# Who adds up the activations at the second feed-forward's entrance: GpSimd in place of VectorE

## What was changed

The four terms of the second feed-forward are formed by GpSimd, which has done its sums for the second layer norm by then. It waits for both halves of `y` and for the matmuls of the output projection, then forms the four in a row. The first feed-forward's terms stay on VectorE, and the low halves of all terms as well.

```diff
-TERM_SUM = ({("U", 1, 0): 0, ("U", 2, 0): 1, ("U", 3, 0): 2, ("U", 0, 1): 3},
-            {("U", 3, 0): 0, ("U", 0, 1): 1, ("U", 1, 1): 2, ("U", 2, 1): 3})
+TERM_SUM = {("U", 1, 0): 0, ("U", 2, 0): 1, ("U", 3, 0): 2, ("U", 0, 1): 3}
...
             all_norm_sums(1)
+
+            def second_term(i):
+
+                if i in (1, 3):
+                    pool.wait_ge(term_sum, 4 + (1 if i == 1 else 2))
+                low, high = ([y[:, h * HK:(h + 1) * HK, tok(c)] for c in range(2)] for h in range(2))
+                first, second = ((low[1], low[0]), (high[1], terms[0]), (high[1], low[1]), (high[0], terms[1]))[i]
+                pool.tensor_tensor(terms[i], first, second, ALU.subtract).then_inc(term_sum, 1)
+
+            for c in range(2):
+                pool.wait_ge(aff_done[c], 2 * KD)
+                pool.wait_ge(mm_done[c], FFN2_BASE)
+            for i in range(4):
+                second_term(i)
             all_norm_sums(2)
...
-            def term(li, i):
...
-                else:
-                    for c in range(2):
-                        dve.wait_ge(aff_done[c], 2 * KD)
-                        dve.wait_ge(mm_done[c], FFN2_BASE)
...
                 dve.tensor_tensor(terms[i], first, second, ALU.subtract).then_inc(term_sum, 1)
...
-                        if step in TERM_SUM[li]:
-                            term(li, TERM_SUM[li][step])
+                        if l == 0 and step in TERM_SUM:
+                            term(TERM_SUM[step])
```

More of the change, by code:

```diff
@@ L1116, in weight_sum, with term @@
                 ins.then_inc(sum_done, 1)
-            def term(li, i):
[L1120 to L1125, removed]
-                else:
-                    for c in range(2):
-                        dve.wait_ge(aff_done[c], 2 * KD)
-                        dve.wait_ge(mm_done[c], FFN2_BASE)
+            def term(i):
+                for j in range(len(X_PARTS)):
+                    dve.wait_ge(x_in[j], 16)
                 if i in (1, 3):
-                    dve.wait_ge(term_sum, 4 * li + (1 if i == 1 else 2))
-                first, second = ((part(0, 1), part(0, 0)), (part(1, 1), terms[0]), (part(1, 1), part(0, 1)),
-                                 (part(1, 0), terms[1]))[i]
+                    dve.wait_ge(term_sum, 1 if i == 1 else 2)
+                low, high = ([xin[c][:, h * HK:(h + 1) * HK, :] for c in range(2)] for h in range(2))
+                first, second = ((low[1], low[0]), (high[1], terms[0]), (high[1], low[1]), (high[0], terms[1]))[i]
                 dve.tensor_tensor(terms[i], first, second, ALU.subtract).then_inc(term_sum, 1)
```

## The computation

```python
h1 = layer_norm(ALPHA * x  + 0.5 * swiglu(x,  ffn1_w1, ffn1_w3, ffn1_w2), ln1_g, ln1_b)
h2 = layer_norm(ALPHA * h1 + mixer(h1), ln2_g, ln2_b)
y  = layer_norm(ALPHA * h2 + 0.5 * swiglu(h2, ffn2_w1, ffn2_w3, ffn2_w2), ln3_g, ln3_b)

def swiglu(x, w1, w3, w2):
    return (jax.nn.silu(x @ w1) * (x @ w3)) @ w2
```

## Baseline

| what | value |
|---|---|
| time, median of 3 runs (lowest to highest) | 1083.22 us (1082.34 to 1084.2) |
| profiled execution | 1080.31 us, span 1078.5 us |
| TensorE busy | 1047.1 us, 97% |
| VectorE busy | 811.7 us, 75% |
| ScalarE busy | 477.9 us, 44% |
| GpSimd busy | 120.8 us, 11% |
| mean granted TensorE clock | 0.992 |
| TensorE idle before products 6, 7 and 4 of the second feed-forward's first pair | 1.68, 2.73 and 2.38 us |

### Its profile

How to read it: one execution, slowest core, us unless ns; L and a number is a source line. 1 busy time by engine, 2 the same in 40 slices (tenths; PEclk the granted TensorE clock), 3 DMA queues, 4 the chain that set the end, 5 groups by cost and what they waited for, 6 DMA issues and landing times.

```text
span 1078.5 us, 20812 instructions
## 1 busy us (share of the span) xinstructions
PE 1047.1 (97%) x8197; PEld 1028.9 (95%) x8197; DVE 811.7 (75%) x1335; ACT 477.9 (44%) x846; POOL 120.8 (11%) x126
## 2 busy tenths in 40 slices
PE   8999999999999999999999999979999999999995
PEld 8999999999998989998899999979999999999994
DVE  6994999549986776976545576898589964799665
ACT  5543555225554333474542253645355532455423
POOL 2000000000002438400000024300000000000043
PEclk9999999999999999999999999999999999999998
DMA  9333423213234132211122250112332232232302
GB/s 321 111 103 112 138 85 115 101 60 118 85 111 137 59 120 98 69 60 30 60 89 80 98 186 31 40 59 91 106 99 101 96 118 79 79 118 79 118 1 84
DMA packets 60065, 103.71 MB, mean 96 GB/s; under 512 B 6648, under 2 KB 19256, under 8 KB 59944
## 3 DMA queue, kind: packets, MB, share of 16 engines
q1 hardware_dynamic: 58656, 97.94, 27.0%
q0 software_dynamic: 1312, 4.44, 1.2%
HBM read 99.86 MB, written 3.68 MB: 96 GB/s over the span
## 4 chain that ended last, share of the span: by engine, by line
PE 83%; DVE 8%; issue 3%; ACT 2%; POOL 1%; DMA 1%; SPq 1%; DVEq 0%; POOLq 0%; ACTq 0%
PE psum L1622 14%; PE psum L1624 14%; PE psum L1623 14%; PE psum L1696 13%; PE psum L1697 12%; PE psum L1698 12%; DVE y L1265 1%; DVE t_op L1139 1%; DVE ring_lo L1091 1%; POOL p L663 1%; DMA raw<-in_ffn_up 1%; DVE t L1134 1%; DVE stat L1270 1%; PE psum L1831 1%; PE psum L1847 1%
## 5 line engine op out<-in xcount | busy, mean ns | idle before, releaser
L1696 PE MATMUL psum<-t_op,ring_hi 128*128 128x272 f32 x640 | 184.2, 288 | 7.1 <-issue 4.1
L1698 PE MATMUL psum<-t_op,ring_lo 128*128 128x272 f32 x640 | 184.8, 289 | 0.0
L1697 PE MATMUL psum<-t_op,ring_hi 128*128 128x272 f32 x640 | 184.0, 288 | 0.0
L1084 DVE TENSOR_TENSOR ring_lo<-raw,ring_hi 128x1024 fp32r<-128x1024 f32 (+2 forms) x87 | 97.1, 1117 | 98.2 <-ACT ring_hi L767 97.9
L1622 PE MATMUL psum<-act_hi,ring_hi 128*128 128x272 f32 x512 | 149.9, 293 | 4.4 <-DVE ring_lo L1324 2.0
L1624 PE MATMUL psum<-act_hi,ring_lo 128*128 128x272 f32 x512 | 147.9, 289 | 0.0
L1622 PE MATMUL psum<-hid,ring_hi 128*128 128x272 f32 x512 | 147.4, 288 | 0.0
L1623 PE MATMUL psum<-act_lo,ring_hi 128*128 128x272 f32 x512 | 147.4, 288 | 0.0
L1623 PE MATMUL psum<-hid,ring_hi 128*128 128x272 f32 x512 | 147.0, 287 | 0.0
L1624 PE MATMUL psum<-hid,ring_lo 128*128 128x272 f32 x512 | 146.8, 287 | 0.0
L787 ACT ACTIVATE ring_hi<-sums 128x512 fp32r<-128x512 f32 x160 | 99.6, 629 | 102.9 <-PE psum L1698 67.5
(11 more groups left out here) (253 smaller groups left out, 2562.5 us busy)
## 6 DMA issues: line engine op xcount, KB each, us to landing
raw<-in_ffn_up SPq DMA_DIRECT2D x175, 256.0 KB, 2.9
raw<-in_ffn_down SPq DMA_DIRECT2D x64, 256.0 KB, 2.9
raw<-in_mix_wide SPq DMA_DIRECT2D x52, 256.0 KB, 2.8
raw<-in_ffn_down SPq DMA_DIRECT2D x32, 192.0 KB, 2.4
raw<-in_mix_proj SPq DMA_DIRECT2D x32, 128.0 KB, 2.1
raw<-in_w_out SPq DMA_DIRECT2D x16, 256.0 KB, 2.9
y<-in_x SPq DMA_DIRECT2D x2, 1088.0 KB, 12.9
xin<-in_x SPq DMA_DIRECT2D x3, 544.0 KB, 7.3
```

What stands on the lines that cost most here:

```text
L1084: dve.tensor_tensor(lo[:, 0:kn, :], raw[:, n % RAWS, 0:kn, :], hi[:, 0:kn, :], ALU.subtract) \
L1696: pe.matmul(o, w[0][:, k, :], x[0], start=k == 0, stop=False)
L1697: pe.matmul(o, w[0][:, k, :], x[1], start=False, stop=False)
L1698: ins = pe.matmul(o, w[1][:, k, :], x[0], start=False, stop=k == HK - 1)
```

## Forecast, written ahead of the run

The prediction took VectorE as the bound at the second feed-forward's entrance, with TensorE waiting. 4.8 us plus 0.7 for the clock less 0.2 for handovers gave 5.3 us saved: 1077.9 us, between 1075.2 and 1081.2 us.

## On the chip

The kernel needs nearly the same time, 0.35% more.

The kernel became slower: 1085.86 us (median of 12 runs, 1084.0 to 1087.2) against 1082.28 us before (median of 12 runs, 1079.2 to 1084.2). The ratio is 1.0035, 95% interval 1.0026 to 1.0044, which is 2.8 to 4.8 us.

A forecast was written before the change was run, and what follows sets the result against it.

The forecast's parts named there:

- handovers between the engines: Second feed-forward's entrance: passing work between engines was to cost 0.2 us of the gain.
- VectorE as the bound, and the 4.8 us taken from it: Second feed-forward's entrance: TensorE waits for gapless VectorE; removing four subtractions, about 1.20 us each, saves some 4.8 us.
- GpSimd's work as free for VectorE: Second feed-forward's entrance: GpSimd need only deliver terms in time; the sum counts no loss on VectorE's other instructions.
- GpSimd's speed: Second feed-forward's entrance: 2.1 to 4.0 us per 1,088-element term; at 4.0 us only 2.5 us are left.
- The prediction's worry, that the engines slow each other: Entrance: shared memory reads slow both engines, 6.4 us a term, fourth ready at 725 us, kernel ends near 1089 us.
- The clock's return: TensorE's granted clock, 0.72 from 721 to 727 us, costs about 1.7 us; shorter waits return 0.7 us.
- upper bound of 4.0 us a term: GpSimd's slowest addition, 2.47 us, scaled per element to 1,088; fourth term then ready near 716 us.

## Looking back

### Why the prediction was wrong

The forecast was 1077.9 us, some 5 us faster (4.8 us taken off VectorE, 0.7 us for TensorE's clock, less 0.2 us for handovers between the engines); measured were 1085.86 us, 3.6 us slower. No run tells the handovers apart. Point by point:

**VectorE as the bound, and the 4.8 us taken from it: right.** The prediction read that VectorE works without a gap at the entrance while TensorE waits, and that four subtractions, 1.20 us each, are on the path. With the four subtractions left out on every engine, product 4, the last at the entrance to wait for VectorE, started 4.81 us sooner and the kernel took 1077.55 us against 1082.26 us.

**GpSimd's work as free for VectorE: the step that failed.** The prediction took 4.8 us from VectorE and asked of GpSimd only whether the terms come in time; its sum has no term for what GpSimd's work does to VectorE's other instructions. The main cause of the slowdown is that GpSimd's subtractions stop VectorE. While one ran, a cast or a low half on VectorE, whose inputs all lie in SBUF, did not get on; it ended 0.2 to 0.3 us after GpSimd's instruction. Two casts and two low halves at the entrance took 9.50 us in place of 1.48 us, so 8.0 us were lost where 4.8 us had been won. With nearly the same GpSimd work (1,056 columns in place of 1,088) added beside an unchanged VectorE, and its output unused, the kernel took 1090.08 us against 1082.26 us. The two parts, measured one by one, are -4.7 and +7.8 us; their sum, +3.1 us, lies within the measured 2.8 to 4.8 us.

The Trainium skill, in "SBUF — State Buffer", section "SBUF: two separate sides", says that VectorE and GpSimd have one pair of ports in common, which is "an exclusive lock, not a bandwidth split", and that it is held for the whole instruction. The traces agree: with each GpSimd subtraction cut in four, the longest cast fell from 2.17 to 0.91 us. The same section counts among VectorE's instructions concerned those with two inputs in SBUF; the traces agree here too, in that the gated product, with one input in PSUM, took 0.44 us inside a GpSimd subtraction. The cast has one input, in SBUF, and was held as well (2.17 us in place of 0.30).

**GpSimd's speed: right within its range.** The prediction set 2.1 to 4.0 us for a term; it was 2.55 to 2.74 us, and the last term was ready 13 us before VectorE came to its low half. The prediction's worry, that the engines slow each other, was priced on GpSimd's side alone, as late terms after 6.4 us each. The cost came on the other side. The Trainium skill, in "GPSIMD Engine Reference", section "Engine selection", puts GpSimd at about twice VectorE's time for two inputs; the trace agrees, with 2.6 against 1.20 us. At that ratio, work moved from a full VectorE costs it more than it sheds, as long as GpSimd runs beside instructions that it holds up.

**The clock's return: not seen.** The prediction counted 0.7 us for a granted clock that would stay up with shorter waits. The windows over the first 12 us from the start of product 4, before and with the subtractions left out, are alike:

```profile
721.55:733.55 12.00, 12.00 (x83) 12.00 (x84) 11.67 (x20) 4.95 (x9) 0.00 (x0) 0.86 0.25 89
```

```profile
717.23:729.23 12.00, 12.00 (x83) 12.00 (x84) 11.67 (x20) 4.97 (x9) 0.00 (x0) 0.86 0.27 89
```

The granted clock is 0.86 in both, with 83 matmuls in both. After the change it is 0.86 again.

**What the profile before had shown.** The hold-up stood in the trace before, some 20 us ahead of the entrance, where GpSimd forms the norm's sums. The timelines of VectorE and GpSimd there, and all 55 + 16 + 16 subtractions of that line into the ring (minimum/median/maximum in ns):

```profile
681.75 1.78 DVE L1084 TENSOR_TENSOR ring_lo<-raw,ring_hi 128x1024 fp32r<-128x1024 f32 x1
...
681.21 1.25 POOL L663 TENSOR_TENSOR p<-p 128x272 f32<-128x272 f32 x1
...
L1084 DVE TENSOR_TENSOR ring_lo<-raw,ring_hi x87: 680/1224/2336, 11.5 to 1005.7; 128x1024 fp32r<-128x1024 f32 x55, 128x768 fp32r<-128x768 f32 x16, 128x512 fp32r<-128x512 f32 x16
```

A low half of 1,024 columns, whose like takes 1.22 us, took 1.78 us next to a GpSimd sum that was still running. That row held the price that the prediction left out. So did the slowest of GpSimd's window sums, 2.47 us, from which the prediction took its upper bound of 4.0 us a term:

```profile
409.32 2.29 DVE L1084 TENSOR_TENSOR ring_lo<-raw,ring_hi 128x1024 fp32r<-128x1024 f32 x1 [2.76 <-ACT ring_hi L767]
...
410.61 2.47 POOL L714 TENSOR_TENSOR wins<-wins 128x664 f32<-128x664 f32 x1
```

VectorE's low half, in place of 1.22 us, took 2.29 us and ended at 411.61 us, beside a GpSimd sum that had started at 409.22 us and ran 1.31 us; the next sum started before VectorE was done and ended 1.47 us after it. So the 2.47 us fit a wait for VectorE's instruction, where most window sums took 1.31 us.

### What to carry to other kernels

Work moved from VectorE to GpSimd is not off VectorE's path: as long as GpSimd's instruction runs, count VectorE's instructions whose inputs all lie in SBUF as standing still (casts and two-input subtractions did here), and compare GpSimd's whole time with the time taken away (here 10.5 us, from the start of GpSimd's first subtraction to the end of its fourth, against 4.8 us). Before such a move, look in the trace for the same VectorE instruction with and without GpSimd beside it; a longer duration, not idle time, is the sign. The place for GpSimd's work should be a stretch in which VectorE is idle or reads PSUM, though no run here tried one. Cutting the work into smaller instructions shortens each wait (the longest cast from 2.17 to 0.91 us) but hardly their sum (8.0 to some 7.0 us).

### What the runs showed that was not expected

With GpSimd's subtractions cut into pieces of 272 columns the two engines took turns: VectorE's instructions were mostly 0.4 to 0.6 us longer, and GpSimd's four pieces of a term went from 3.33 us at first to 5.07 us. So both engines lose time, and neither starves.

A dip of TensorE's clock appeared late. The windows from 300 to 340 us behind the start of product 4, before and after the change:

```profile
1021.55:1061.55 40.00, 40.00 (x310) 39.52 (x311) 23.77 (x35) 14.24 (x26) 19.84 (x22) 1.00 0.08 29
```

```profile
1026.57:1066.57 40.00, 40.00 (x298) 39.52 (x299) 22.57 (x33) 14.20 (x25) 19.43 (x21) 0.96 0.08 29
```

The granted clock was 0.96 there after the change, with GpSimd's work added and with it in pieces, and 1.00 before and with the subtractions left out; 12 matmuls fewer fit into the 40 us. From the start of product 4 to the end of the span it is 1085.0 - 726.57 = 358.43 us after the change and 1078.5 - 721.55 = 356.95 us before, 1.48 us more. Between the entrance and this stretch the rows are alike. These are single executions, and the mean granted clock differs among executions of one kernel too (0.986 to 0.989 after the change, 0.987 to 0.992 before). The medians follow the delay of product 4 to within 0.4 us without the dip, and no run tells why it came: it stays open.
